# Stage 1 of a diffusion trunk layer on eight cores: a list-scheduled order of half-array matmuls in place of a hand-made one

### What is the reference?

```python
h = _rmsnorm(x, n1) * (1 + sc1) + sh1        # sh1, sc1, ... = silu(c) @ w_mod + b_mod
aq, ak, av, bq, bk, bv, ga, gb = jnp.split(h @ w_in, SPLIT_POINTS, axis=-1)
aq, ak = rope(rmsnorm(aq, qg)), rope(rmsnorm(ak, kg))       # per head; rope on latent tokens only
a_o = block_attention(aq, [ctx_ak, ak], [ctx_av, av])       # 8 query heads, 2 key heads, head_dim 64
b_o = neighbourhood_attention(bq, bk, bv, ctx_bk, ctx_bv, rel_bias)   # 8 rows x 16 columns + 512 context keys
x = x + g1 * ((sigmoid(ga) * (a_o @ w_br_a) + sigmoid(gb) * (b_o @ w_br_b)) @ w_out)
h2 = _rmsnorm(x, n2) * (1 + sc2) + sh2
y = _rmsnorm(x + g2 * (square(relu(h2 @ w1)) @ w2), gf)
```

### Which lines change?

The static order of stage 1 now comes from a small list scheduler (Order1), which steps an estimated clock: at each step it takes the second half of a score, else new scores, else the second half of a value product, else a new value product, else a piece of a projection group. The four PSUM pairs are one pool that scores, accumulators and groups share. Projection, bias and value matmuls of 128 rows of contraction become pairs of 64-row matmuls into two banks, with the halves exchanged in a second phase that waits for the first on a semaphore. Groups are merged two by two (VQ holds BV and AQ). The attention units of a tile can start as soon as its queries and keys are there. The modulation's last 32 chunks go as 16 pairs over tiles 0 to 7, each loaded after the pair before (before, they were done by tile 3); the groups keep one fixed order. The first weights and context tensors are rearranged on the host (float32 still), so that each partition reads one contiguous run, and are loaded in another order; all of the modulation's first half is loaded at once. The root for the norms moves from two ScalarE functions to a power on GpSimd.

```diff
+def first_groups():
+
+    out = [("M", 0, x) for x in range(8)] + [("T", 0, 0), ("T", 0, 1)]
+    late = []
+    for i in range(10):
+        seq = [("BK", i, 0), ("VQ", i, 0)] + late + [("KV", i, 0), ("VQ", i, 1), ("BK", i, 1)]
+        seq += [("VQ", i, 2), ("KV", i, 1)]
+        if i == 0:
+            seq[1:1] = [("CX", 0, 0), ("CX", 0, 1)]
+        if i >= 8:
+            seq.append(("BT", i, 0))
+        if i + 1 < 10:
+            seq.append(("T", i + 1, 0))
+        seq += [("VQ", i, 3), ("QT", i, 0), ("BQ", i, 0)]
+        if i + 1 < 10:
+            seq.append(("T", i + 1, 1))
+        seq.append(("BQ", i, 1))
+        if i >= 8:
+            seq.append(("BT", i, 1))
+        late = [("QT", i, 1)]
+        if i < 8:
+            for x in range(2):
+                seq.insert(seq.index(("VQ", i, 1 + 2 * x)) + 1, ("M", i + 1, 8 + 2 * i + x))
...
+class Order1(Order):
+
+
+    N_P = 3
...
+    def group_ready(self, g):
+        kind, i, x = self.groups[g]
+        if kind == "M":
+            deps = [("WM", x)]
+        elif kind == "CX":
+            deps = [("CTX",), self.ev("M", 0, 7)]
+        elif kind == "T":
+            deps = [("XN", 4 * i + s) for s in range(4)]
+            if i >= 2:
+                deps.append(("SH", i - 2))
+            if i == 0:
+                deps.append(("MOD1",))
+        elif kind == "QT":
+            deps = [("Q4", 4 * i + 2 * x + 1)]
+            if i >= 1:
+                deps.append(("SQ", i - 1))
+        else:
+            deps = [self.ev("T", i, 1)]
+            if i == 0:
+                deps.append((kind,))
+        if not self.known(deps):
+            return False
+        tile = i if kind != "M" else i - 1
+        if kind not in ("T", "QT") and tile >= 2 and self.n_v < self.first_of[tile - 1]:
+            return False
+        return True
...
+    def make(self):
+        self.n_s = self.n_v = 0
+        self.gi = self.piece = 0
+        self.fill = self.fill_was = None
+        self.half_at = 0.0
+        self.used = {}
+        acc = None
+        second, s_end = None, 0.0
+        opened, v_end = False, 0.0
+        pe = self.steps["pe"]
+        for x in range(8):
+            self.done[("WM", x)] = 22.0 + 8.0 * (x // 2)
+        self.done[("WM", 8)] = 60.0
+        self.done[("CTX",)] = 75.0
+        for kind, t in (("BK", 55.0), ("VQ", 62.0), ("KV", 62.0), ("BQ", 75.0)):
+            self.done[(kind,)] = t
+        for n in range(2):
+            self.done[("XL", n)] = 8.0 + 3.0 * n
+            self.job("act", ("N", n), 1.25, [("XL", n)], 1, ("N", n))
+        self.n_ld = 0
+        while self.n_v < len(self.units) or self.gi < len(self.groups):
+            self.run(self.now)
+            now = self.now
+            if second is not None and now >= s_end + 0.35:
+                u = self.units[second]
+                pe.append(("SB", second, self.s_buf))
+                self.now = now + 0.216 * u.n / 512 + 0.01
+                self.scored(second)
+                second = None
+                continue
+            if second is None and self.n_s < len(self.units) and self.n_s - self.n_v < self.N_P and self.score_ready(self.n_s):
+                n = self.n_s
+                u = self.units[n]
+                if n < 2 or self.done.get(("E", n - 2), 1e9) + 0.1 <= now:
+                    got = self.take(now, ("S", n))
+                    if got:
+                        pe.append(("S", n, got[0], got[1]))
+                        self.s_buf = got[0]
+                        w = 512 if u.kind in ("pa", "pb") else u.n
+                        self.now = now + 0.216 * w / 512 * (2 if u.kind == "loc" else 1) + 0.01
+                        self.n_s += 1
+                        if u.kind == "loc":
+                            second, s_end = n, self.now
+                        else:
+                            self.scored(n)
+                        continue
+            if opened and now >= v_end + 0.35:
+                n = self.n_v
+                u = self.units[n]
+                pe.append(("VB", n, acc))
+                w = 512 if u.kind in ("pa", "pb") else u.n
+                self.now = now + 0.216 * w / 512 + 0.01
+                self.done[("V", n)] = self.now
+                opened = False
+                if u.last:
+                    p = self.pair_no[n]
+                    deps = [("V", n)] + ([("FM", p - 1)] if p else [])
+                    self.job("act", ("FL", p, acc), 1.7, deps, 0, ("FL", p))
+                    acc = None
+                self.n_v += 1
+                continue
+            if False:
+                continue
+            if not opened and self.n_v < self.n_s and self.value_ready(self.n_v):
+                n = self.n_v
+                u = self.units[n]
+                was = None
+                p = self.pair_no[n]
+                if u.first and (p < 2 or ("FM", p - 2) in self.done):
+                    got = self.take(now, ("A", p))
+                    if got:
+                        acc, was = got
+                if acc is not None:
+                    pe.append(("VA", n, acc, was))
+                    w = 512 if u.kind in ("pa", "pb") else u.n
+                    self.now = now + 0.216 * w / 512 + 0.01
+                    opened, v_end = True, self.now
+                    continue
+            if self.piece_of_group():
+                continue
+            self.now += 0.03
+            assert self.now < 5000.0
+        self.run(1e8)
+        self.steps["sp"] = [x[2] for x in sorted(self.steps["sp"])]
+        return self
...
+    def scored(self, n):
+        u = self.units[n]
+        self.done[("S", n)] = self.now
+        w = 512 if u.kind in ("pa", "pb") else u.n
+        deps = [("S", n)] + ([("V", n - self.N_P)] if n >= self.N_P else [])
+        self.job("act", ("E", n, self.s_buf), 0.12 + 2 * w * 0.000833, deps, 0, ("E", n), self.s_buf)
...
+    def piece_of_group(self):
+
+        now = self.now
+        if self.gi == len(self.groups):
+            return False
+        kind, i, x = self.groups[self.gi]
+        n_pieces = 1 if kind in WHOLE else 8
+        if self.fill is None:
+            if not self.group_ready(self.gi):
+                return False
+            got = self.take(now, ("F", self.gi))
+            if not got:
+                return False
+            self.fill, self.fill_was = got
+        if n_pieces > 1 and self.piece == 4 and self.half_at + 0.35 > now:
+            return False
+        self.steps["pe"].append(("f", self.gi, self.piece, self.fill, self.fill_was if self.piece == 0 else None))
+        c = self.cost_of(kind) / n_pieces
+        self.used[i] = self.used.get(i, 0.0) + c
+        now += c
+        self.now = now
+        self.piece += 1
+        if self.piece == 4:
+            self.half_at = now
+        if self.piece < n_pieces:
+            return True
...
+    def steps_pool(self, now, x):
+
+        self.done[("WM", x)] = now + 16.0
+        self.job("pool", ("WL", x), 1.0, [("M", (x - 9) // 2 + 1, x - 1)], 0, ("WL", x))
...
+            def free1(was):
+
+                if was is None:
+                    return
+                if was[0] == "S":
+                    e.wait_ge(exp_done, was[1] + 1)
+                elif was[0] == "A":
+                    e.wait_ge(fin_mul, 2 * was[1] + 2)
+                else:
+                    e.wait_ge(evicted, was[1] + 1)
...
+                elif st[0] == "SB":
+                    _, n, b = st
+                    u = units[n]
+                    e.wait_ge(score_half, loc_no[n] + 1)
+                    for c0, blk, nb in bias_runs(u.i, u.key):
+                        for half in range(2):
+                            h = 1 - half
+                            rows = slice(64 * half, 64 * half + 64)
+                            o = (2 * b + h) * 512 + c0 - u.q0
+                            ins = mm(PS[:, o:o + nb * 128], idb[rows, :], BT[rows, 2 * u.j + h, blk:blk + nb, :], False, True)
+                    ins.then_inc(score_done, 1)
+                elif st[0] in ("VA", "VB"):
+                    n, b = st[1:3]
+                    u = units[n]
+                    part = st[0] == "VB"
+                    swap = (n + part) % 2
+                    if not part:
+                        free1(st[3])
...
+                        e.wait_ge(value_half, n + 1)
+                    for x, t in enumerate(key_tiles(u)):
+                        fresh = not part and x == 0 and u.first
+                        for half in range(2):
+                            h = 1 - half if swap else half
+                            rows = slice(64 * half, 64 * half + 64)
+                            o = (2 * b + h) * 512 + u.q0
+                            ins = mm(PS[:, o:o + u.n], value_of(u, rows, t, h), PT[n % N_P1][rows, h, x * 256:x * 256 + u.n],
+                                     fresh, part and u.last)
+                    ins.then_inc(value_done if part else value_half, 1)
+                else:
```

(209 more changed lines are left out.)

742 lines of the change are left out of this document (444 added, 298 removed).

### Where does the old version spend its time?

The page is one execution under the profiler, slowest core; times in us unless marked ns, Lnnn a source line. Parts: engine busy times, 40 slices in busy tenths (PEclk is TensorE's granted clock), DMA queues, the critical chain, the costliest instruction groups (busy, mean ns, idle before and its releaser), DMA issues.

```text
span 3703.4 us, 69641 instructions; the slowest of 8 cores (3683.9 to 3703.4 us)
## 1 busy us (share of the span) xinstructions
PE 3275.2 (88%) x24718; PEld 1791.3 (48%) x24860; DVE 1301.8 (35%) x2004; ACT 1956.0 (53%) x2501; POOL 740.7 (20%) x650
## 2 busy tenths in 40 slices
PE   1488787888849999999999999983999999999998
PEld 1233333333314445445444445442676676676675
DVE  1344343444523445535444354442221121121121
ACT  1055454555448999998989989920222222222221
POOL 4222221221000101201111021021222222222222
PEclk9899898999969999999999999996999999999999
DMA  9834726698114212202112122017111111110110
GB/s 145 99 70 72 110 55 48 101 140 127 50 42 154 71 35 71 69 20 81 48 41 71 36 65 70 16 58 255 53 58 35 52 58 35 52 58 35 52 58 24
DMA packets 162775, 258.21 MB, mean 70 GB/s; under 512 B 61456, under 2 KB 111248, under 8 KB 157584
## 3 DMA queue, kind: packets, MB, share of 16 engines
q1 hardware_dynamic: 93760, 207.61, 18.9%
q0 software_dynamic: 68688, 46.14, 11.2%
HBM read 221.19 MB, written 103.83 MB: 88 GB/s over the span
## 4 chain that ended last, share of the span: by engine, by line
PE 78%; DMA 5%; ACT 5%; DVE 4%; issue 4%; POOL 1%; SPq 1%; another core or an unknown queue 1%; DVEq 0%; POOLq 0%; ACTq 0%
PE PS L1240 32%; PE PS L1596 30%; PE PS L677 16%; ACT P L1348 3%; DMA wm<-w_mod 2%; DMA wB<-w_in 1%; DMA GF<-gf 1%; DVE ao L989 1%; DVE ao L987 1%; PE PS L1312 1%; ACT PT L821 0%; ACT LS L829 0%; ACT LS L828 0%; DVE hT L867 0%
## 5 line engine op out<-in xcount | busy, mean ns | idle before, releaser
L1348 ACT ACTIVATE P<-PS 128x1024 bf16<-128x1024 f32 x1152 | 1132.4, 1029 | 118.2 <-PE PS L1240 87.7
L1240 PE MATMUL PS<-P,VA 64*128 64x512 bf16 x4608 | 677.3, 376 | 3.1 <-ACT P L1348 0.6
L1596 PE MATMUL PS<-h,W 128*128 128x256 bf16 x5120 | 567.6, 274 | 55.1 <-ACT rl L1646 34.7
L1596 PEld LDWEIGHTS PS<-h,W 128*128 128x128 bf16 x5120 | 503.4, 98 | 120.2 <-issue 55.6
L821 ACT ACTIVATE PT<-PS 128x1024 bf16<-128x1024 f32 (+3 forms) x400 | 336.2, 843 | 417.4 <-PE PS L677 409.8
L1596 PE MATMUL PS<-W,UT 128*128 128x512 bf16 x2500 | 549.4, 379 | 3.2
L1646 ACT ACTIVATE rl<-PS 128x512 f32<-128x512 f32 x320 | 190.8, 597 | 586.7 <-PE PS L1596 536.6
L1240 PE MATMUL PS<-QT,KTA 64*128 64x512 bf16 x2304 | 450.5, 377 | 19.0 <-DMA QT<-QTD 10.1
L1596 PEld LDWEIGHTS PS<-W,UT 128*128 128x128 bf16 x2560 | 250.5, 98 | 297.8
L1240 PE MATMUL PS<-h,wG 64*128 64x512 bf16 x2560 | 361.7, 377 | 4.8 <-DVE mm L1369 2.8
L1240 PEld LDWEIGHTS PS<-P,VA 64*128 64x128 bf16 x4608 | 256.1, 94 | 214.0 <-issue 29.9
(11 more groups left out here) (135 smaller groups left out, 3327.0 us busy)
## 6 DMA issues: line engine op xcount, KB each, us to landing
X<-x SPq DMA_DIRECT2D x40, 512.0 KB, 3.0
x<-X SPq DMA_DIRECT2D x20, 1024.0 KB, 7.4
xt<-xs SPq DMA_DIRECT2D x32, 512.0 KB, 4.5
xr<-xs SPq DMA_DIRECT2D x32, 512.0 KB, 4.9
ys<-x SPq DMA_DIRECT2D x32, 512.0 KB, 3.1
HT<-hT SPq DMA_DIRECT2D x10, 1024.0 KB, 4.9
h<-HT SPq DMA_DIRECT2D x10, 1024.0 KB, 6.7
HT<-hm SPq DMA_DIRECT2D x10, 1024.0 KB, 3.9
```

What stands on the lines that cost most here:

```text
L1240: return e.matmul(out, lhsT=l, rhs=r, start=first, stop=last, skip_group_check=True)
L1348: e.activation(out=P2[u % N_P2][:, :, :].rearrange("p h q -> p (h q)"), in_=pair2(b), func=AF.Exp, scale=0.125).then_inc(exp2, 1)
L1596: return e.matmul(out, lhsT=l, rhs=r, start=first, stop=last, skip_group_check=True)
```

### How long did it take before?

| what | before |
|---|---|
| time, median of 3 runs (lowest) | 3695.5 us (3694.7) |
| profiled execution, time | 3705.0 us |
| profiled execution, span of the slowest core | 3703.4 us |
| TensorE busy | 3275.2 us, 88% of the span |
| ScalarE, VectorE, GpSimd busy | 1956.0, 1301.8, 740.7 us |
| mean granted TensorE clock, core 0 | 0.960 |

### What was expected?

Stage 1 was taken as waiting mostly for weights until 186 us, then TensorE-bound with holes at head pairs. Gains 70 + 80 + 30 + 20 less 20 make 180 us, so 3695 - 180 = 3515 us, range 3435 to 3600.

### Faster or slower?

Run time went down by 2.5%.

| what | before | after |
|---|---|---|
| time, median of three | 3695.5 us | 3601.5 us |
| ratio after/before, 95% interval | | 0.9748 [0.9722, 0.9773] |
| span of the slowest core in the profile | 3703.4 us | 3607.8 us |
| TensorE busy | 3275.2 us | 3222.2 us |
| first load of stage 2's queries issued (end of stage 1) | 1102.9 us | 1010.0 us |

The changed kernel's three were 3599.3, 3601.5 and 3609.4 us, so a difference of 10 us between two kernels is no more than the spread of one. The profiles are of the slowest core, core 0 before and core 6 after. Nearly all of the gain is in stage 1: its end moved by 92.9 us, the span by 95.6 us. The forecast was 3515 us.

The account below looks back on a forecast made before the run.

Parts of the forecast that it names:

- First loads give back 70 of the 111 us of weight waits: Head of stage 1, until 186 us: contiguous first loads and no wait for all context tensors ahead of modulation save some 70 us.
- A pool of accumulators gives back 80 of the 115.5 us that value products wait for the accumulator's reader: Head pairs in stage 1: accumulators from a pool of four save some 80 of 115.5 us waited over 47 times.
- Earlier attention and overlap with the prompts, 30 us of that idle time: Prompt tiles: attention starting within its own tile and overlapping the prompts saves some 30 of TensorE's 61 idle us.
- One kind of array use and a steadier clock, 20 us: Eight latent tiles: one kind of array use instead of a mix, and a steadier clock, save perhaps 20 us.
- Phases and modulation loads cost 20 us: Stage 1: second phases wait for first ones, and tiles 3 to 7's modulation loads queue behind weight copies; 20 us lost.
- The forecast's strongest way to a small gain, ten waits of 17.1 us for modulation weights: Modulation pairs behind copies stop TensorE 171 us in all instead of 20, giving 3666 us; chance 0.10 for within 2%.

### Why was the prediction right in direction and wrong in size?

The forecast was a gain of 180 us, from 3695 to 3515 us; the gain was 94 us, to 3601.5 us, just above the stated range, which ended at 3600. The main cause of the measured outcome has two sides. The change as a whole shortened stage 1 by about 170 us, and one new loss, which the forecast didn't name, took 70 us of the kernel's time back (77 us at the end of the stage): the stores of the gates, 4096 pieces of 4 bytes, which the change moved from 575 us to 715 us, into the last weight copies. There they stopped SyncE's queue for 91 us, the load of tile 9's x behind them came late, and TensorE stood still for 84 us. With the same bytes stored in 32-byte runs at the same place, the kernel took 3532 us, 70 us less, and within the stated range.

That the 170 us are near the forecast's 180 is in part luck: terms that were too large and one that was too small cancel, and some 37 us come from places for which the forecast had no gain. In three stretches of stage 1, with the gates stored in 32-byte runs: 28 us up to tile 0's stored queries, 62 us over the seven tiles behind, 81 us from there to the end.

Step by step:

- *First loads give back 70 of the 111 us of weight waits.* Over-sized. Tile 0's queries were stored at 158 instead of 186 us, 28 us earlier. TensorE still waits 87 us before 150 us (36.8, 34.2, 12.0, 3.7), and the DMA share is 0.96 in the first 112 us. With w_mod and w_in in their own layout, tile 0's queries were stored 11 us later and the kernel took 3605 to 3613 us. The forecast counted the waits as if the shape of the loads caused most of them, where the engines stayed full with the new shape too.
- *A pool of accumulators gives back 80 of the 115.5 us that value products wait for the accumulator's reader.* The waits did vanish, but not by that cause: with the second accumulator forbidden in the scheduler (and the gates in 32-byte runs) the kernel was only 5 to 6 us slower, and TensorE still never waited for the reader. The seven tiles gained 62 us in all, against the 80 us of this term and the 20 us of the array's. Some 37 of the 62 are neither: before, TensorE waited 20.3 us for modulation weights that came late, and lost some 17 us behind the gates' stores at 575 us, which weren't free there either. The sum also had an overlap: of the 61 us in which TensorE was idle with the prompts, 48.0 us were waits for the same reader, already in the 115.5.
- *Earlier attention and overlap with the prompts, 30 us of that idle time.* Under-sized: from tile 7's stored queries to the end of the stage took 155.6 us instead of 234.4, 79 us less. TensorE was busy 168 us of that stretch before and 131 us after, so about half of the gain is idle time and half busy time. The forecast looked at idle time alone and not at work that moves ahead of it or at the clock: when tile 7's queries were stored, 27 of the 32 latent head pairs had been read out before and 29 after, and the granted clock rose from 0.84 to 0.92 in that stretch.
- *One kind of array use and a steadier clock, 20 us.* With 128-row matmuls in the same new order the kernel was 10 to 20 us slower (3619 us), and 19 us behind at tile 6's queries, before the hole. So the size was about right for the array form alone. The granted clock rose from 0.92 to 0.98 (150 to 700 us), but it was 0.98 with 128-row matmuls too, so the form isn't what steadied it.
- *Phases and modulation loads cost 20 us.* This is the step that failed. It looked at the modulation's loads as the victim of the copies; no wait of TensorE for them is left in the trace after, and its own waits between the phases are 2.3 us. The victim was what hangs on the modulation's end, the stores of the gates, which are in SyncE's queue ahead of x, and they cost 70 us, against the 20 us forecast for everything on this side. The forecast's strongest way to a small gain, ten waits of 17.1 us for modulation weights, didn't happen.

What the scheduler puts first, attention work ahead of projections, brought nothing: with an even mix of the two in the same list scheduler (and the gates in 32-byte runs) the kernel took 3523 to 3525 us, against 3531 to 3532. Take off the 170 us what runs or traces give a size: head (28, of which 11 by the weights' layout), modulation waits (20), the loss behind the stores before (17), array form (12 to 19), second accumulator (6) and priority (none). Some 80 to 90 us are left, an estimate. It is argued, and not shown by itself, that the list scheduling makes up most of this (each step placed where its inputs are ready, with PSUM as one pool). Attention that starts within its own tile, the modulation's spread over eight tiles and the norms' root on GpSimd are also in it, and no run takes them out or puts the old fixed order beside the new matmuls.

Putting the 4-byte stores late, at 893 us instead of 715 and with no copies in flight, gave 3546 to 3563 us, and issuing the copies earlier, with the stores at 739 us, 3567 to 3580 us: both remove the hole, and both leave a cost of the pieces on their neighbours (a 128 KB store took 24.1 us instead of 1.8, x loads 34.5 us).

### What carries over to other kernels?

When a change spreads work out over a stage, follow what hangs on its last step, small transfers too, to the new time at which it runs, and ask which queue it shares and what is in flight then. A wait that ends on one resource is not worth its length to whoever adds that resource: test whether an order that fills the gap does as well. An engine whose program is a fixed list turns one late load into a stop for work that doesn't need it.

### What was not expected of the hardware?

Sixteen kilobytes in 4096 pieces of 4 bytes hold the DMA engines for some 35 us even by themselves: before, with hardly a copy in flight, from 575 to 640 us the queue of SyncE's transfers took 88.2% of the sixteen engines' time for 3.36 MB, and two stores of attention output took 21.4 us each. Beside weight copies of 2 MB the same stores took 82 us to land, and kept the issuing queue itself from passing for 30, 16 and 44 us. In 512 pieces of 32 bytes the four issues took 0.3 to 0.8 us each. A host layout with long runs, in contrast, moved a DMA-bound head by only 11 us, though the first 150 us had 11,096 packets with it and 31,815 with the weights' own layout.
